# Norms fused on VectorE, a new order between FFN1 and the projections, and attention values in groups of four key blocks

## The edit

- VectorE does both passes of every norm: (x - mean) * gain, then times the scale factor plus shift. ScalarE's centring and GpSimd's shift are gone, and GpSimd's third small operation.
- The evacuations of the key and lx projections move from VectorE to ScalarE.
- Norm 1 is put into the ticks of `out`, its statistics are taken between FFN1's evacuations; norm 2 of the tile before goes into `pk`. The first transposes come two together, and each waits for its own bank of `out`'s result only. `t2` stands between the `pg` products.
- The values and row sums of four key blocks are computed together; the exponentials have five buffers (they had four).
- The last row-sum additions wait for each other, as their operand now shares the result's tile; gain and shift vectors have a semaphore each.

```diff
     def proj(n, back):
 
         out = []
-        for tc in range(4):
-            out.append(Tick("t1", n, i=tc))
-            if tc < 2:
-                out[-1].cast.append((1, n, tc + 2))
-            out.append(Tick("v", n, i=tc, chunks=(E_V, E_V + 1) if tc == 0 else ()))
+        for nm, tc in (("t1", 0), ("t1", 1), ("v", 0), ("t1", 2), ("v", 1), ("t1", 3), ("v", 2), ("v", 3)):
+            out.append(Tick(nm, n, i=tc, chunks=(E_V, E_V + 1) if (nm, tc) == ("v", 0) else ()))
+            if back is not None and (nm, tc) in (("t1", 1), ("v", 0)):
+                out[-1].cast.append((1, n, 2 + (nm == "v")))
         out.append(Tick("fg", n))
         for nm, base in (("pk", E_K), ("pq", E_Q), ("px", E_LX)):
             for c in range(4):
                 out.append(Tick(nm, n, i=c, chunks=(base + c // 2,) if c % 2 == 0 else ()))
-                if back is not None:
-                    if nm == "pk":
-                        out[-1].lnx.append((2, back, c))
-                    if nm == "pq":
-                        out[-1].lng.append((2, back, c))
-                    if nm == "px":
-                        out[-1].cast.append((2, back, c))
+                if back is not None and nm == "pk":
+                    out[-1].lnu.append((2, back, c))
+                    out[-1].lnv.append((2, back, c))
+                if back is not None and nm == "px":
+                    out[-1].cast.append((2, back, c))
         out.append(Tick("cum", n))
         for c in range(4):
+            if back is not None and c == 3:
+                out.append(Tick("t2", back, i=3))
             out.append(Tick("pg", n, i=c, chunks=(E_LG + c // 2,) if c % 2 == 0 else ()))
-        if back is not None:
-            out += [Tick("t2", back, i=tc) for tc in range(4)]
+            if back is not None and c < 3:
+                out.append(Tick("t2", back, i=c))
...
-    def outp(n):
+    def outp(n, first):
+
 
         out = [Tick("out", n, dh=dh, i=i, chunks=(E_OUT + 2 * dh + 1 - i,)) for i in range(2) for dh in range(2)]
         for tc in range(4):
             out[3].lns.append((2, n, tc))
+        if first is not None:
+            for tc in range(4):
+                out[1 if tc < 2 else 2].lnu.append((1, first, tc))
+                out[1 if tc < 2 else 2].lnv.append((1, first, tc))
+            out[3].cast += [(1, first, 0), (1, first, 1)]
...
-            host[tc + 1].lnx.append((3, n, tc))
-            host[tc + 2].lng.append((3, n, tc))
-            host[tc + 10].out_rows.append((n, tc))
+            host[2 * tc + 4].lnu.append((3, n, tc))
+            host[2 * tc + 5].lnv.append((3, n, tc))
+            host[tc + 14].out_rows.append((n, tc))
...
             for _, it in tk.items:
-                it.behind = prev
-                prev = None
+                if it.kind == "F" or (it.kind == "A" and len(waiting) == 4):
+
+                    self.pv_groups += 1
+                    it.behind, waiting = waiting, []
+                    for b in it.behind:
+                        b.group = self.pv_groups
+                    if b.j == 4 * b.n + 3:
+                        it.pair_done = (b.n, b.c)
+                        self.p_end[(b.n, b.c)] = self.pv_groups
                 if it.kind != "F":
                     it.s = s
                     s += 1
                 if it.kind == "A":
                     it.q = q
                     q += 1
-                    prev = it
+                    waiting.append(it)
                 if it.kind == "G":
                     self.g_at[(it.n, it.c)] = it.s
-                b = it.behind
-                if b is not None and b.j % 2 == 1:
-                    self.pv_groups += 1
-                    b.group = self.pv_groups
-                    if b.j == 4 * b.n + 3:
-                        it.pair_done = (b.n, b.c)
-                        self.p_end[(b.n, b.c)] = self.pv_groups
...
-    Pt = sb("Pt", [128, 4, 2, T], BF16)
+    Pt = sb("Pt", [128, NP, 2, T], BF16)
...
-        def values(it):
-
-            n, kc, j = it.n, it.c, it.j
-            c0 = max(0, j - 4 * n) * 128
-            last = j == 4 * n + 3
-            if j == 0 and (n, kc) != (0, 0):
+        def values(its):
+
+            n, kc = its[0].n, its[0].c
+            if its[0].j == 0 and (n, kc) != (0, 0):
                 pe.wait_ge(sm["a_ocp"], 4 * n + kc)
-            if j >= 4 * n:
-                pe.wait_ge(sm["p_mask"], 2 * (16 * n + 4 * kc + (j - 4 * n)) + 2)
-            for e in range(2):
-                pe.wait_ge(sm["a_score"], 2 * it.s + 1 + e)
-                h = 2 * kc + e
-                mm(bank(6)[64 * e:64 * e + 64, c0:T], Vb[:, j, 64 * h:64 * h + 64], Pt[:, it.q % 4, e, c0:T], j == 0, last)
-            if j % 2 == 0:
-                return
-            if j == 1 and (n, kc) != (0, 0):
+            for it in its:
+                j = it.j
+                c0 = max(0, j - 4 * n) * 128
+                if j >= 4 * n:
+                    pe.wait_ge(sm["p_mask"], 2 * (16 * n + 4 * kc + (j - 4 * n)) + 2)
+                pe.wait_ge(sm["a_score"], 2 * it.s + 2)
+                for e in range(2):
+                    h = 2 * kc + e
+                    mm(bank(6)[64 * e:64 * e + 64, c0:T], Vb[:, j, 64 * h:64 * h + 64], Pt[:, it.q % NP, e, c0:T], j == 0, j == 4 * n + 3)
+            if its[0].j == 0 and (n, kc) != (0, 0):
                 pe.wait_ge(sm["d_sums"], 4 * n + kc)
-            for jj in (j - 1, j):
-                cc = max(0, jj - 4 * n) * 128
-                qq = it.q - (j - jj)
+            for it in its:
+                j = it.j
+                c0 = max(0, j - 4 * n) * 128
                 for e in range(2):
-                    g = e if n == 0 else 2 * (jj % 2) + e
-                    first = jj == 0 if n == 0 else jj < 2
-                    final = last and (n > 0 or jj == j)
-                    ins = mm(bank(7)[32 * g:32 * g + 32, cc:T], ones[:], Pt[:, qq % 4, e, cc:T], first, final)
+                    g = e if n == 0 else 2 * (j % 2) + e
+                    first = j == 0 if n == 0 else j < 2
+                    final = j == 4 * n + 3 or (n > 0 and j == 4 * n + 2)
+                    ins = mm(bank(7)[32 * g:32 * g + 32, c0:T], ones[:], Pt[:, it.q % NP, e, c0:T], first, final)
             ins.then_inc(sm["s_pv"], 1)
...
             elif k == "t1":
                 tc = tk.i
                 if n > 0:
-                    pe.wait_ge(sm["d_out"], 8 * (n - 1) + 8)
+                    pe.wait_ge(sm["d_out"], 8 * (n - 1) + 2 * (tc % 2) + 1)
...
-                    pe.wait_ge(sm["d_out"], 8 * (n - 1) + 8)
+                    pe.wait_ge(sm["d_out"], 8 * (n - 1) + 2 * (tc % 2) + 2)
...
-                        pe.wait_ge(sm["d_out"], 8 * (n - 1) + 8)
+                        pe.wait_ge(sm["d_out"], 8 * (n - 1) + 4 + c + 1)
...
-                if it.q // 2 >= 2:
-                    ac.wait_ge(sm["s_pv"], it.q // 2 - 1)
+                if it.q >= NP:
+                    ac.wait_ge(sm["s_pv"], (it.q - NP) // 4 + 1)
...
-        def centered(w, n, tc):
-
-            ac.wait_ge(sm["p_rstd"], ln_cnt(w, n, tc))
-            xs = xres[:, n % 2, tc, :]
-            act(xs, xs, AF.Identity, scale=rs[:, tc, 1:2], bias=rs[:, tc, 2:3]).then_inc(sm["a_x"], 1)
...
+            elif k == "pk":
+                c = tk.i
+                ac.wait_ge(sm["s_k"], 4 * n + c + 1)
+                act(kT[:, c, n * T:n * T + T], bank(c), AF.Copy).then_inc(sm["a_k"], 1)
+            elif k == "px":
+                c = tk.i
+                ac.wait_ge(sm["p_halo"], n + 1)
+                ac.wait_ge(sm["s_lx"], 4 * n + c + 1)
+                act(lx[:, c, 3:3 + T], bank(c), AF.Copy).then_inc(sm["a_lx"], 1)
...
-            dv.wait_ge(sm["a_x"], ln_cnt(w, n, tc))
             if w == 2:
-                dv.wait_ge(sm["lnB_full"], 32 * (n + 1))
-                par = lnB
+                dv.wait_ge(sm["lnBg_full"], 16 * (n + 1))
             else:
-                dv.wait_ge(sm["lnA_full"], lnA_cnt[(1 if w == 1 else 2, n)])
-                par = lnA
-            eng.tensor_tensor(out=xs, in0=xs, in1=par[:, 0, :], op=ALU.mult).then_inc(sm["d_xg"], 1)
+                dv.wait_ge(sm["lnAg_full"], lnA_cnt[(1 if w == 1 else 2, n)])
+            dv.wait_ge(sm["d_mv"], ln_cnt(w, n, tc))
+            eng.scalar_tensor_tensor(out=xs, in0=xs, scalar=mv[:, tc, 0:1], in1=(lnB if w == 2 else lnA)[:, 0, :], op0=ALU.subtract, op1=ALU.mult).then_inc(sm["d_xg"], 1)
+
+        def shift(w, n, tc):
+
+            xs = xres[:, n % 2, tc, :]
+            if w == 2:
+                dv.wait_ge(sm["lnBb_full"], 16 * (n + 1))
+            else:
+                dv.wait_ge(sm["lnAb_full"], lnA_cnt[(1 if w == 1 else 2, n)])
+            dv.wait_ge(sm["p_rstd"], ln_cnt(w, n, tc))
+            dv.wait_ge(sm["d_xg"], ln_cnt(w, n, tc))
+            eng.scalar_tensor_tensor(out=xs, in0=xs, scalar=rs[:, tc, 1:2], in1=(lnB if w == 2 else lnA)[:, 1, :], op0=ALU.mult, op1=ALU.add).then_inc(sm["d_x"], 1)
...
```

(107 more changed lines are left out.)

45 lines of the change are left out of this document (16 added, 29 removed).

## The computation

```python
x <- LN1(alpha*x + 0.5*FFN1(x))                       # FFN: (silu(x Wg) * (x Wu)) Wd, 1024 -> 4096 -> 1024
z = x @ w_in                                          # q, k, v, lx, lg of 512 columns each, fg of 8
fox = softmax(q k^T / 8 + cum_t - cum_s, s <= t) @ v  # 8 heads of 64; cum: running sum of log_sigmoid(fg)
rec = rg_lru(causal_conv4(lx));  lru = gelu(lg) * rec
x <- LN2(alpha*x + [fox ; lru] @ w_out)
x <- LN3(alpha*x + 0.5*FFN2(x))
LN(x) = (x - mean) * rsqrt(var + eps) * g + b         # over 1024 columns
```

## The kernel as it stood

| what | before |
|---|---|
| time, median of 3 (lowest, highest) | 3953.97 us (3952.99, 3954.85) |
| profiled execution: its time, span of the slowest core | 3955.97 us, 3954.4 us |
| busy: TensorE (PE), VectorE (DVE), ScalarE (ACT), GpSimd (POOL) | 3682.7, 1619.2, 1458.5, 616.1 us |
| PE's share of the chain that ended last | 85% |
| mean granted clock of TensorE on that core | 0.975 |
| gain on VectorE (L846), 128x1024 | x96, mean 2066 ns |
| shift on GpSimd (L1040), 128x1024 | x96, mean 2769 ns |
| value matmuls (Pt,Vb), row-sum matmuls (Pt,ones) | x1152, 224.2 us busy; x1152, 112.3 us busy |

### One profiled run, no edit

The page is one execution under the profiler, slowest core; times in us unless marked ns, Lnnn a source line. Parts: engine busy times, 40 slices in busy tenths (PEclk is TensorE's granted clock), DMA queues, the critical chain, the costliest instruction groups (busy, mean ns, idle before and its releaser), DMA issues.

```text
span 3954.4 us, 53689 instructions; the slowest of 8 cores (3942.3 to 3954.4 us)
## 1 busy us (share of the span) xinstructions
PE 3682.7 (93%) x18224; PEld 1532.6 (39%) x18224; DVE 1619.2 (41%) x2223; ACT 1458.5 (37%) x2263; POOL 616.1 (16%) x951
## 2 busy tenths in 40 slices
PE   7979799998999989998999989999899999899897
PEld 3434344343444434443343433433333333333343
DVE  2245544434435344443443344433343433334342
ACT  1033243213333243332543335444255443566420
POOL 1121321214111121102101021010210101100111
PEclk9989899999999999999999999999999999999998
DMA  9979879897896657654455533344333444222343
GB/s 181 183 139 184 166 125 171 185 234 162 174 184 210 181 128 174 178 171 144 116 164 153 164 130 111 123 144 160 123 112 119 138 160 144 80 75 87 111 157 121
DMA packets 160537, 589.96 MB, mean 149 GB/s; under 512 B 18064, under 2 KB 18064, under 8 KB 159248
## 3 DMA queue, kind: packets, MB, share of 16 engines
q1 hardware_dynamic: 117936, 428.94, 32.3%
q0 software_dynamic: 42336, 157.58, 25.2%
HBM read 669.57 MB, written 74.45 MB: 188 GB/s over the span
## 4 chain that ended last, share of the span: by engine, by line
PE 85%; DMA 6%; DVE 3%; issue 3%; ACT 2%; POOL 1%; POOLq 0%; DVEq 0%; ACTq 0%; SPq 0%
PE pbig L481 84%; DMA ws<-wch 4%; ACT xT L682 1%; DMA hT<-lnp 1%; DVE xT L867 1%; POOL xres L1040 1%; DVE xres L820 1%; DMA wscr<-ws 1%; DVE xres L846 1%; ACT sg L682 0%; DVE stat L824 0%; ACT Pt L682 0%; POOL rs L1031 0%; DVE u L873 0%; PE pbig L653 0%
## 5 line engine op out<-in xcount | busy, mean ns | idle before, releaser
L481 PE MATMUL pbig<-xT,ws 128*128 128x512 bf16 x9216 | 2087.1, 381 | 57.7 <-ACT xT L682 21.7
L481 PEld LDWEIGHTS pbig<-xT,ws 128*128 128x128 bf16 x9216 | 864.0, 98 | 1148.7 <-issue 179.8
L481 PE MATMUL pbig<-ws,hT 128*128 128x512 bf16 x4096 | 916.4, 380 | 5.1 <-DMA ws<-wch 5.1
L682 ACT ACTIVATE Pt<-pbig,biasT 128x512 bf16<-128x512 f32 (+3 forms) x1152 | 686.7, 650 | 550.2 <-PE pbig L481 549.6
L938 DVE SCALAR_TENSOR_TENSOR sg<-sg,pbig 128x512 f32<-128x512 f32 x512 | 350.6, 685 | 954.1 <-ACT sg L682 953.5
L682 ACT ACTIVATE sg<-pbig 128x512 f32<-128x512 f32 x512 | 305.7, 597 | 1145.1 <-PE pbig L481 1142.5
L481 PEld LDWEIGHTS pbig<-ws,hT 128*128 128x128 bf16 x4096 | 387.8, 98 | 486.0 <-issue 39.0
L955 DVE TENSOR_TENSOR hT<-sg,pbig 128x512 bf16<-128x512 f32 x512 | 351.7, 687 | 362.1 <-PE pbig L481 356.2
L820 DVE SCALAR_TENSOR_TENSOR xres<-pbig,xres 128x512 f32<-128x512 f32 x192 | 127.8, 686 | 557.5 <-PE pbig L481 557.4
L1017 POOL DMA_DIRECT2D ws<-wch x284 | 153.3, 541 | 1076.3 <-PE pbig L481 970.7
L1048 POOL TENSOR_SCALAR_AFFINE_SELECT Pt<-Pt 128x128 bf16<-128x128 bf16 x256 | 75.4, 299 | 1512.8 <-ACT Pt L682 1510.3
(11 more groups left out here) (78 smaller groups left out, 1313.9 us busy)
## 6 DMA issues: line engine op xcount, KB each, us to landing
ws<-wscr SPq DMA_DIRECT2D x596, 512.0 KB, 3.7
ws<-wch POOLq DMA_DIRECT2D x284, 512.0 KB, 10.1
wscr<-ws SPq DMA_DIRECT2D x110, 512.0 KB, 9.9
hT<-lnp SPq DMA_DIRECT2D x48, 512.0 KB, 7.3
xres<-x SPq DMA_DIRECT2D x32, 512.0 KB, 6.2
out<-xres SPq DMA_DIRECT2D x32, 512.0 KB, 5.9
xT<-xt POOLq DMA_DIRECT2D x8, 1024.0 KB, 13.0
wgate_sb<-wgate POOLq DMA_DIRECT2D x1, 256.0 KB, 15.9
```

Source lines behind the costliest of these rows:

```text
L481: return eng.matmul(out, lhsT=lhsT, rhs=rhs, start=start, stop=stop)
L682: return eng.activation(out=out, in_=in_, func=func, **kw)
```

## A guess before measuring

TensorE, busy 93% of the span, was taken as the bound, with time to come only from its idle stretches, slow clock and waste: 3954 - 98 (seams) - 14 (gates) - 60 (attention) - 5 (end) + 5 (stalls) = 3782 us, range 3750 to 3840.

## On the chip

New time over old: 0.9468, so faster.

The changed kernel takes 3743.38 us (median of 4 runs, 3742.76 to 3745.83) against 3954.27 us for the kernel before: 210.9 us less, ratio 0.9468 (95% interval 0.9452 to 0.9485). In some executions of these kernels one die runs at a lower clock and the time is longer; every ratio here leaves them out.

A forecast was written before the change was run, and what follows sets the result against it.

The forecast's parts named there:

- The seam: Between FFN1 and the projections: 17 us lost at each of seven seams, 14 of them saved, 98 us in all.
- I keep 3 us per seam as lost: Allowance at the seven FFN1-to-projections seams: 3 of the 17 us lost at each were assumed to stay.
- The attention: Value and row-sum matmuls: grouping four blocks saves 0.46 us in each of 144 groups, 66 us, counted as 60.
- The transposes between the gate projections: Second wait (transposed copies): transposes put between the gate projections hide another 2 us per tile, 14 us.
- The ends: End of the kernel: with the norms off GpSimd, the end gains about 5 us.
- New stalls: VectorE's longer queue may cause new stalls that take 5 us back.
- The strongest counter-case: VectorE's two norm passes delay evacuations and FFN gate products by 25 us per tile: about 3975 us; slower given 0.04.

## Looking back

### Why the prediction was right in kind and too cautious in size

Forecast were 3782 us (3750 to 3840), measured 3743. The main cause of the 211 us: the seam between FFN1 and the projections lost its idle time and its slow clock. Over the seven seams that follow an output projection this is 118 of the 213 us by which the traces differ (mean of eight cores), 16.8 us each; at one of them the way from the end of the output projection to the key products fell from 28.3 to 11.8 us. Second comes the grouping of four key blocks in the attention, about 57 us. Point by point:

- **The seam: forecast 98 us, measured 118.** The mechanism was right. The step that failed is the allowance "I keep 3 us per seam as lost", for which no row stood: the work at a seam was put at 11 us, and 11.8 us are used, so less than 1 is lost. Of the 16.8 us per seam, the runs with one thing undone give back 7.0 for letting each transpose and product wait only for its own bank of the output projection, 4.6 for the order of transposes and value products, and 0.9 or less for the fusion of the norm. They add up to 12.5; the other 4.3 were not isolated. What is left by subtraction is above all the norm's new place, with the first half's evacuation between its rows: with the bank waits alone put into the old kernel a stop of 2.9 us stayed, behind two gain passes of 3.3 us. That the place is worth the 4.3 is argued and not shown, as no run moved it alone.
- **The clock was part of it, and counted.** In the old kernel the first eight products behind the stop took 3.57 us and now take 1.89, and the first transposes 1.01 us against 0.61 at the higher level: an estimate from these rows is 2 us of the 16.8. The mean granted clock rose from 0.975 to 0.992. With the bank waits put back a stop of 5.1 us returned, the granted clock fell to 0.82 on average over the next 13 us, and 1.5 us per seam were lost on top. By the Trainium skill, page "TensorE: Matmul & The Clock Gate", section "What's actually happening", the half rate is the default state and activity releases it. The trace agrees in the main: at the last six seams TensorE never stops for long and the granted clock stays at 1.00; at the first a stop of 3.2 us is left, and the lower level follows it on seven of eight cores.
- **The attention: forecast 60 us, measured about 57.** The FFN phases in which attention runs are 56.5 us shorter. With the attention alone put back to single blocks the kernel took 57 us more (uncertain by 12). That the cause is the change of matmul shape, and not fewer waits, was shown by keeping the groups and alternating values and row sums twice in each: the same sixteen matmuls took 1.77 us in place of 1.53, 0.12 us per extra change, and the kernel 30 us more. The Trainium skill, page "TensorEngine Tiling (Array Packing)", section "Key Properties", says that changing the tiling mode drains TensorE. The rows fit that and give the price here, 0.12 us; they do not show what TensorE does in it.
- **The transposes between the gate projections: forecast 14 us, measured 18.6.** The stage is 2.7 us shorter at each tile, not 2.
- **The ends: forecast 5 us, measured about 20.** This is the other term that was mis-sized. The forecast counted only the tail, which gave 7.3. The last tile's transposes before FFN2 gave 5.3 (they were 3.3 us apart, at GpSimd's pace, and are now 1.2), the first tile's transposes 4.2, and its FFN1 with the wait for its norm 3.4.
- **New stalls: forecast 5 us lost; no stage grew.** Small waits in the attention did (for exponentials from 2.4 to 9.7 us, for the gates' inputs from 18.0 to 23.8), but they lie inside the 57. With single blocks again the gates' wait was 17.5 us, so it grew with the grouping and not with VectorE's longer queue.
- **The strongest counter-case did not come.** VectorE was to be overloaded by both passes of each norm. It is as busy as before, 1621 against 1619 us: the two passes take 242 us where the slowed gain took 195, and the key and lx evacuations, 44 us, went to ScalarE. A gain pass alone took 1.23 us, beside GpSimd's shift 3.3. The Trainium skill, page "SBUF — State Buffer", section "Who interferes with whom", says that a VectorE instruction with two SBUF inputs contends with a GpSimd instruction that reads SBUF, and the trace agrees. The case was also priced wrongly: 25 us per tile make 3957 us over seven tiles and 3982 over eight, not 3975.
- **The fusion of the norms is the smaller part of what it is named for.** With all norms on three engines again, in the new places, the kernel took 35 us more (uncertain by 12); a middle seam lost at most 0.9 us of it, and 14 us were at the first tile, the last tile and the end, where no other work hides a norm. About 8 us in the first three tiles stay unexplained.

The terms that were too small, 20 at the seam, 15 at the ends, 5 at the gates, and the 5 us of stalls that did not come, less 3 in the attention, make up the 41 us between 172 forecast and 213 found in the traces.

### What to carry to other kernels

When a stop is to be removed, count how much real work lies in it and assume that little else stays if the producers are clearly done earlier; a fixed loss "for safety" needs its own row. Split a wait for all banks into waits for each, but look at what stands ahead of it on other engines. Undone in the finished kernel the split cost 7.0 us per seam, and alone in the old one it gave 6.8 to 7.3 at five seams. At the other two it gave nothing, as GpSimd issued the next weights only behind 11.2 us of its part of the norm. Where small matmuls of another shape are scattered between large ones, collect as many of one shape as the buffers allow; each change saved was worth 0.12 us here, with no work removed.

### What the runs showed of the hardware

- A change between the two small matmul shapes (64 and 32 columns of weights) costs 0.12 us of TensorE's time even with nothing to wait for: (1.77 - 1.53) / 2 from two orders of the same sixteen matmuls.
- The length of one stop does not tell whether the clock falls. With the bank waits alone in the old kernel, a stop of 2.56 us and a copy wait of 1.26 us at the third seam were followed by the lower level (eight products in 3.57 us). On another core a stop of 2.53 us and the same wait at the seventh were not (1.89 us). Four waits of 1.3 us with work between them never cost the clock at the last six seams. In the changed kernel it fell once in the attention of the last tiles, behind waits of 1.2 us at most, on seven of eight cores (on the slowest core four products took 1.89 us, the time of eight at the higher level).
- Two fused passes on VectorE take 1.28 us each for 128x1024 float32, 2.56 us together; one gain pass took 1.23 us alone and 3.3 us beside GpSimd's addition, 2.07 on average.
